# Attention: two heads take turns by groups of 512 queries, with their loads in quarters in that order

**Profile.** The page is one execution under the profiler, slowest core; times in us unless marked ns, Lnnn a source line. Parts: engine busy times, 40 slices in busy tenths (PEclk is TensorE's granted clock), DMA queues, the critical chain, the costliest instruction groups (busy, mean ns, idle before and its releaser), DMA issues. The chain is left out here.

```text
span 2435.6 us, 35128 instructions
## 1 busy us (share of the span) xinstructions
PE 2170.3 (89%) x11996; PEld 1857.5 (76%) x11997; DVE 1453.7 (60%) x1897; ACT 1226.3 (50%) x1724; POOL 820.9 (34%) x730
## 2 busy tenths in 40 slices
PE   4999999997799999998899929999999999999950
PEld 3788888886677787777788718888888888888850
DVE  6322323332688887887666576665567687666428
ACT  5321210111688888887434226664556666565523
POOL 1222122220566666665555401122122122121116
PEclk9999999999899999999899959999999999999985
DMA  4333321111633322221444357888688898896535
GB/s 164 121 113 112 106 76 44 44 39 42 192 96 79 79 61 64 57 59 28 165 147 138 118 214 261 288 299 287 208 288 302 293 382 294 291 363 210 149 95 242
DMA packets 173048, 402.45 MB, mean 165 GB/s; under 512 B 11808, under 2 KB 44576, under 8 KB 168864
## 3 DMA queue, kind: packets, MB, share of 16 engines
q1 hardware_dynamic: 151136, 332.47, 39.5%
q0 software_dynamic: 17712, 65.31, 10.8%
q10 hardware_dynamic: 4112, 3.55, 0.4%
HBM read 316.08 MB, written 85.21 MB: 165 GB/s over the span
## 5 line engine op out<-in xcount | busy, mean ns | idle before, releaser
L512 PE MATMUL p_proj_ps<-p_h_tr,p_w_hi 128*128 128x512 f32 x1536 | 478.5, 393 | 1.6 <-DVE p_qk_out L404 1.6
L726 POOL TENSOR_TENSOR a_share<-a_share,a_left 128x512 f32<-128x512 f32 (+2 forms) x320 | 333.6, 1047 | 208.9 <-DVE a_left L801 201.0
L512 PEld LDWEIGHTS p_proj_ps<-p_h_tr,p_w_hi 128*128 128x128 f32 x1536 | 285.2, 188 | 59.0 <-issue 2.3
L1638 DVE TENSOR_TENSOR e_w_lo<-w_raw,e_w_hi 128x1024 fp32r<-128x1024 f32 x256 | 296.0, 1218 | 34.6 <-ACT e_w_hi L1596 33.5
L512 PE MATMUL p_proj_ps<-p_h_tr,p_w_lo 128*128 128x512 f32 x768 | 299.4, 390 | 0.0
L1694 PE MATMUL e_half_ps<-e_w_hi,e_tok_tr 128*128 128x256 f32 x1536 | 280.4, 281 | 0.0
L801 DVE TENSOR_TENSOR_SCAN a_left<-a_keep,a_left,a_zero_ps 128x513 f32<-128x513 f32 x192 | 239.8, 1269 | 24.6 <-ACT a_keep L780 24.5
L1694 PE MATMUL e_out_ps<-e_w_hi,e_hid_tr 128*128 128x512 f32 x768 | 254.0, 402 | 0.0
L1694 PE MATMUL e_gate_ps<-gate_hi,e_tok_tr 128*128 128x512 f32 x768 | 250.9, 398 | 2.6 <-DVE e_tok_tr L1643 2.6
L1596 ACT CAST e_w_hi<-w_raw 128x2048 fp32r<-128x2048 f32 x128 | 237.3, 1908 | 27.7 <-DMA w_raw<-w_down_in 27.7
L1694 PEld LDWEIGHTS e_half_ps<-e_w_hi,e_tok_tr 128*128 128x128 f32 x1536 | 239.3, 189 | 2.2
(11 more groups left out here) (241 smaller groups left out, 4345.6 us busy)
## 6 DMA issues: line engine op xcount, KB each, us to landing
w_raw<-w_gate_in SPq DMA_DIRECT2D x32, 2048.0 KB, 10.2
w_raw<-w_up_in SPq DMA_DIRECT2D x32, 2048.0 KB, 13.3
w_raw<-w_down_in SPq DMA_DIRECT2D x32, 2048.0 KB, 13.4
qk_scratch<-p_qk_out SPq DMA_DIRECT2D x32, 512.0 KB, 3.5
p_w_raw<-w_in_in POOLq DMA_DIRECT2D x25, 512.0 KB, 4.4
even_heads<-qk_scratch SPq DMA_DIRECT2D x24, 512.0 KB, 10.6
p_region<-x_in SPq DMA_DIRECT2D x16, 512.0 KB, 4.3
v_scratch<-p_region SPq DMA_DIRECT2D x32, 256.0 KB, 3.0
```

What stands on the lines that cost most here:

```text
L512: last = pe.matmul(proj_ps[tg][:], w[parity][:, k, :], h[:, k, tg * BANK:(tg + 1) * BANK], start=n == 0, stop=n == len(terms) - 1)
L726: pool.tensor_tensor(share_now, share_now, left[n % E_BUFS][:, i, after], ALU.mult).then_inc(weighted, 1)
L1638: dve.tensor_tensor(quarter(lo[w], q), quarter(raw[w][0 if w == down else parity], q), quarter(hi[w], q).bitcast(F32), ALU.subtract).then_ ...
```

**Timings so far.**

| | us |
|---|---|
| median of 3 runs | 2437.14 |
| lowest and highest | 2434.86, 2438.79 |
| the profiled execution's own time | 2437.25 |
| its span in the profile | 2435.6 |
| PE busy | 2170.3 (89%) |
| DVE busy | 1453.7 (60%) |
| ACT busy | 1226.3 (50%) |
| POOL busy | 820.9 (34%) |

**Task.**

```python
SEQ, N_HEADS, HEAD_DIM, QBLK = 2048, 8, 64, 128

def block(args):                       # one block of 128 queries
    qblk, i = args
    z = jnp.einsum("bhqd,bhkd->bhqk", qblk.astype(jnp.float32), kf) * scale
    qpos = i * QBLK + jnp.arange(QBLK)
    mask = kpos[None, :] < qpos[:, None]
    log_keep = jnp.where(mask, jax.nn.log_sigmoid(-z), 0.0)
    suffix = lax.cumsum(log_keep, axis=3, reverse=True) - log_keep
    a = jnp.where(mask, jnp.exp(jax.nn.log_sigmoid(z) + suffix), 0.0)
    return jnp.einsum("bhqk,bhkd->bhqd", a, vf)

h = layer_norm(x, ln0_g, ln0_b)
proj = jnp.matmul(h, w_in[l])          # conv B, C, x | q | k | v
conv_out = cb * causal_short_conv(cc * cx, conv_w[l])
attn_out = stick_breaking_attention(q, k, v)
mixed = concatenate([rms_norm(conv_out, g_conv[l]), rms_norm(attn_out, g_attn[l])])
h = layer_norm(DEEPNORM_ALPHA * h + matmul(mixed, w_out[l]), ...)
h = layer_norm(DEEPNORM_ALPHA * h + moe(h, ...), ...)
```

**Change tried.** The order of (head, group) becomes: group 0 of heads 0 and 1, group 1 of heads 0 and 1, and so on; heads 2 to 7 are worked one after the other as before. The loads of heads 0 and 1 are cut into quarters of 512 tokens and issued in that order, each quarter with a semaphore of its own; the queries of the very first quarter are issued by ScalarE. The output stores follow the new order. Head 2 is loaded after head 0's last group, and head 3 after head 1's.

```diff
--- before.py
+++ after.py
@@ -593,7 +593,10 @@
 
 
 
-    steps = [(head, group, kb) for head in range(HEADS) for group in range(TG) for kb in range(group, -1, -1)]
+
+    order = ([(head, group) for group in range(TG) for head in range(2)] +
+             [(head, group) for head in range(2, HEADS) for group in range(TG)])
+    steps = [(head, group, kb) for head, group in order for kb in range(group, -1, -1)]
     n_steps = len(steps)
     n_pairs = 2 * n_steps
     QT = BANK // P
@@ -609,7 +612,7 @@
         return (2 * (n % 2) + i + 1) * P if diagonal(n) else BANK
 
     def group_of(n):
-        return TG * steps[n // 2][0] + steps[n // 2][1]
+        return order.index(steps[n // 2][0:2])
 
     def ends_group(n):
         return n % 2 == 1 and steps[n // 2][2] == 0
@@ -642,6 +645,7 @@
         out_ps = m_.ps("a_out_ps", [P, BANK])
         zero_ps = m_.ps("a_zero_ps", [P, BANK])
 
+        first_landed = [[m_.sem(f"a_first_landed{head}_{group}") for group in range(TG)] for head in range(2)]
         head_landed = [m_.sem(f"a_head_landed{i}") for i in range(2)]
         vals_landed = [m_.sem(f"a_vals_landed{i}") for i in range(2)]
         const_ready, hidden_ready = m_.sem("a_const_ready"), m_.sem("a_hidden_ready")
@@ -663,45 +667,61 @@
         fold_slots = [even_done + VALUE_LAG + 3 + late for late in (0, 3, 6, 9)]
         zero_row_ready, idle_cleared = m_.sem("a_zero_row_ready"), m_.sem("a_idle_cleared")
 
+        def load_keys(engine, head, part, tokens, landed):
+            k_rows = slice(D_ATTN + head * HEAD_DIM, D_ATTN + (head + 1) * HEAD_DIM)
+            rows = slice(part * HEAD_DIM, (part + 1) * HEAD_DIM)
+            engine.dma_start(keys[head % 2][rows, tokens].bitcast(F32), qk_dram[part, k_rows, tokens]).then_inc(landed, 16)
+
+        def load_queries(engine, head, part, tokens, landed):
+            q_rows = slice(head * HEAD_DIM, (head + 1) * HEAD_DIM)
+            rows = slice(part * HEAD_DIM, (part + 1) * HEAD_DIM)
+            for which, dst in enumerate((q_hi, q_lo)):
+                engine.dma_start(dst[head % 2][rows, tokens].bitcast(F32), qk_dram[which, q_rows, tokens]
+                                 ).then_inc(landed, 16)
+
+        def load_values(engine, head, tiles, landed):
+            engine.dma_start(vals[head % 2][:, tiles, :].bitcast(F32), v_dram[head, :, tiles, :]).then_inc(landed, 16)
+
         with nc.Block() as block:
 
             @block.sync
             def _(sp):
                 def stage_in(head):
                     b = head % 2
-                    k_rows = slice(D_ATTN + head * HEAD_DIM, D_ATTN + (head + 1) * HEAD_DIM)
-                    q_rows = slice(head * HEAD_DIM, (head + 1) * HEAD_DIM)
                     for part in range(2):
-                        rows = slice(part * HEAD_DIM, (part + 1) * HEAD_DIM)
-                        for dst, src in ((keys, qk_dram[part, k_rows, :]), (q_hi, qk_dram[0, q_rows, :]),
-                                         (q_lo, qk_dram[1, q_rows, :])):
-                            sp.dma_start(dst[b][rows, :].bitcast(F32), src).then_inc(head_landed[b], 16)
-                    sp.dma_start(vals[b][:].bitcast(F32), v_dram[head, :, :, :]).then_inc(vals_landed[b], 16)
-
-                stage_in(0)
-                stage_in(1)
+                        load_keys(sp, head, part, slice(0, SEQ), head_landed[b])
+                        load_queries(sp, head, part, slice(0, SEQ), head_landed[b])
+                    load_values(sp, head, slice(0, TILES), vals_landed[b])
+
+                for head, group in order[:2 * TG]:
+                    tokens, landed = slice(group * BANK, (group + 1) * BANK), first_landed[head][group]
+                    for part in range(2):
+                        load_keys(sp, head, part, tokens, landed)
+                        if (head, group) != (0, 0):
+                            load_queries(sp, head, part, tokens, landed)
+                    load_values(sp, head, slice(group * QT, (group + 1) * QT), landed)
                 sp.dma_start(row_gain[:], g_mix).then_inc(row_gain_landed, 16)
                 sp.dma_start(w_raw[:], w_out.rearrange("(k p) n -> p k n", p=P)).then_inc(w_landed, 16)
-                for head in range(HEADS):
-                    for group in range(TG):
-                        g = TG * head + group
-                        row = D_CONV + head * HEAD_DIM
-                        sp.wait_ge(out_ready, g + 1)
-                        sp.dma_start(mixed_dram[row:row + HEAD_DIM, group * BANK:(group + 1) * BANK],
-                                     head_out[g % 2][:]).then_inc(out_sent[g % 2], 16)
-                        if head == HEADS - 1 and group == 0:
-
-                            sp.wait_ge(out_sent[0], 16 * (TG * (HEADS - 1) // 2 + 1))
-                            for tile in range(2):
-                                sp.dma_start(ch_raw[tile][:], mixed_dram[:, tile * P:(tile + 1) * P].rearrange(
-                                    "(k p) t -> p k t", p=P)).then_inc(ch_landed[tile], 16)
-                    if head == 0:
-
-                        sp.wait_ge(zero_row_ready, 1)
-                        sp.dma_start(h1_dram[SEQ:SEQ + P, :], zero_row[:]).then_inc(idle_cleared, 16)
-                        sp.dma_start(sum_dram[SEQ:SEQ + P, :], zero_row[:, 0:D]).then_inc(idle_cleared, 16)
-                    if head + 2 < HEADS:
-                        stage_in(head + 2)
+                for g, (head, group) in enumerate(order):
+                    row = D_CONV + head * HEAD_DIM
+                    sp.wait_ge(out_ready, g + 1)
+                    sp.dma_start(mixed_dram[row:row + HEAD_DIM, group * BANK:(group + 1) * BANK],
+                                 head_out[g % 2][:]).then_inc(out_sent[g % 2], 16)
+                    if head == HEADS - 1 and group == 0:
+
+                        sp.wait_ge(out_sent[0], 16 * (TG * (HEADS - 1) // 2 + 1))
+                        sp.wait_ge(out_sent[1], 16 * (TG * (HEADS - 1) // 2))
+                        for tile in range(2):
+                            sp.dma_start(ch_raw[tile][:], mixed_dram[:, tile * P:(tile + 1) * P].rearrange(
+                                "(k p) t -> p k t", p=P)).then_inc(ch_landed[tile], 16)
+                    if group == TG - 1:
+                        if head == 0:
+
+                            sp.wait_ge(zero_row_ready, 1)
+                            sp.dma_start(h1_dram[SEQ:SEQ + P, :], zero_row[:]).then_inc(idle_cleared, 16)
+                            sp.dma_start(sum_dram[SEQ:SEQ + P, :], zero_row[:, 0:D]).then_inc(idle_cleared, 16)
+                        if head + 2 < HEADS:
+                            stage_in(head + 2)
                 sp.wait_ge(idle_cleared, 32)
 
             @block.gpsimd
@@ -728,6 +748,8 @@
 
             @block.scalar
             def _(act):
+                for part in range(2):
+                    load_queries(act, 0, part, slice(0, BANK), first_landed[0][0])
                 act.preload_act_table_set("sigmoid_and_others")
                 act.wait_ge(const_ready, 2)
                 act.copy(hidden[:], hidden_f[:]).then_inc(hidden_ready, 1)
@@ -844,8 +866,11 @@
                 def scores(n):
                     head, group, kb = steps[n // 2]
                     b, w = head % 2, width(n, 1)
-                    if group == 0 and n % 2 == 0:
-                        pe.wait_ge(head_landed[b], 6 * 16 * (head // 2 + 1))
+                    if head < 2:
+                        if starts_group(n):
+                            pe.wait_ge(first_landed[head][group], 7 * 16)
+                    elif group == 0 and n % 2 == 0:
+                        pe.wait_ge(head_landed[b], 6 * 16 * (head // 2))
                     if n >= Z:
                         pe.wait_ge(keep_ready, n - Z + 1)
                     for i in range(2):
@@ -875,8 +900,8 @@
                     head, group, kb = steps[n // 2]
                     b, g, first = head % 2, group_of(n), (n % 2) * PAIR
                     if starts_group(n):
-                        if group == 0:
-                            pe.wait_ge(vals_landed[b], 16 * (head // 2 + 1))
+                        if group == 0 and head >= 2:
+                            pe.wait_ge(vals_landed[b], 16 * (head // 2))
                         if g >= 1:
                             pe.wait_ge(out_ready, g)
                     if plain(n):
```

**Predicted.** PE works in one fixed order, so a score waiting for a load stops the whole attention stage. A 13 us third-head wait less 3.5 us kept at the opening made 9.5 us slower: 2446 us, range 2439 to 2452.

**Effect.** Change in run time: +0.62%.

| | before | changed |
|---|---|---|
| median, us | 2437.14 | 2451.18 |
| lowest and highest of 5 runs, us | 2433.6, 2438.79 | 2450.19, 2453.45 |
| ratio to before, 95% interval | | 1.0062 [1.0047, 1.0076] |
| span of the profiled execution, us | 2435.6 | 2451.8 |

The changed kernel is 14.0 us slower by the medians. The forecast was 2446 us, slower, with a range up to 2452.

What follows compares the result with a forecast made beforehand.

Steps and rivals of the forecast that it cites:

- The first score comes 10 us earlier, at 609.5: Opening of the attention stage: first group needs 1 MB instead of 3 MB, at 200 GB/s; 10 us gained.
- The pipeline then runs as before, 18.2 us to the first output: Opening: outputs follow the first score by 18.2 us, then groups of two and four pairs take 5.3 and 13.5 us.
- The store of the first group lands near 653 and holds the third output; 3.5 of the 10 us remain: Opening: store queued behind output weights landing about 651.4; third output wants its buffer at 646.5, so 6.5 us go.
- Head 2's loads come 13 us late: Passage to the third head: loads take 21 us after head 0's end, wanted after 7.9 us; PE stops 13 us.
- The sum: Whole kernel: 13 us lost at the third head less 3.5 us kept at the opening, 9.5 us slower.
- The way to the other side, loads at 400 GB/s: Third head's loads at 400 GB/s: it waits about 3 us, opening keeps up to 10 us, time 2430 us.

**Why the prediction was right in direction and short in size.**

The main cause of the slowdown is the wait for head 2's loads. They overwrite the buffers of head 0, and SyncE issues them behind head 0's last store. By turns, only one more group, head 1's last, is left then. PE stood still for 14.9 us ahead of head 2's first score, and the interval between the outputs around it grew from 26.8 to 42.6 us. With head 0's last group moved ahead of head 1's third, and nothing else changed, the kernel took 2436.95 us instead of 2451.18: the time of before (2437.14).

The steps of the prediction, one by one:

- **The first score comes 10 us earlier, at 609.5.** Right: 610.23 instead of 619.69, since the first quarter needs 1 MB instead of 3. That part is real: with the quarter loads in the old order of heads the kernel took 2429.41 us, where the kernel before took 2436.76 beside it.
- **The pipeline then runs as before, 18.2 us to the first output.** It took 21.3. The sum never asked when the second quarter lands: head 1's first scores, those of the third pair, waited 3.2 us for it, until 617.08. The traces put the whole loss there: these scores came 6.9 us after the very first one instead of 3.4, and from them to the first output it was 14.5 us instead of 14.8. The 3.1 us cost nothing in the end, by the next step.
- **The store of the first group lands near 653 and holds the third output; 3.5 of the 10 us remain.** The mechanism was right, and a size was off: the store held VectorE until 655.97. That landing is a fixed point in time, set by the queue and not by the pipeline, so it takes whatever the pipeline has gained by then: by the old pace the third output would have come at 610.23 + 18.2 + 5.3 + 13.5 = 647.2, VectorE stood idle for it from 649.2, and it came at 655.97. At the old pace from the old first score it would have come at 656.7. So 0.7 us remained, and 0.2 after the fourth group, where 3.5 were forecast. What was mis-sized is the queue: the sum let the weights land at 651.4 as before, but cut into quarters the loads went more slowly (138 to 218 GB/s in their first ten microseconds), and loads and weights ended 4 us later, near 655.5. With the weights loaded behind two stores the kernel took 2445.51 us, 5.7 less. The Trainium skill, "DMA: Bandwidth & Descriptors", section "Two DMAs through the same engine are not ordered", says that within one queue of a DMA engine descriptors start in order. The trace agrees: the store was issued just behind the weights, at 638.5, and VectorE's wait for it ended at 655.97, just behind their landing at 655.5; with the weights behind it, it held nobody.
- **Head 2's loads come 13 us late.** The mechanism was right and its size was short: 15.8 us. The loads took 22.3 us from head 0's end (736.99 to 759.32) instead of 21.0, and were wanted 7.4 us after it instead of 7.9, which gives the wait of 14.9 us. The remaining 0.9 us came after the wait, when PE restarted at the lower clock. The loads' rate was forecast well: 202 to 227 GB/s in most slices, where before it was 202 to 214. Of the 22.3 us, 3.0 belong to two stores of zero rows ahead of them: with those behind the loads the kernel took 2447.46 us.
- **The sum.** 13 - 3.5 = 9.5 us were forecast. The traces have 15.8 at head 2 and 0.2 left of the opening, about 15.5 in all, and the medians differ by 14.0; the profiled execution of the changed kernel was the slowest of its five (2453.45 us). The step that failed is the size of what the store leaves of the opening: 3.5 us were forecast and 0.2 remained, since the weights landed near 655.5 instead of 651.4 and the store held VectorE until 655.97 instead of 653. The wait of the third head was undersized beside it, 13 us instead of 15.8. The two make up the error of the sum, 3.3 and 2.8 us.
- **The way to the other side, loads at 400 GB/s,** did not happen. For that case the prediction had the third head wait about 3 us, the opening keep its 10 us, and the time be 2430. But by its own terms a third head that hardly waits leaves only the 3.5 us of the opening, and the runs say the same: with that wait alone gone the kernel took 2436.95 us, and only with the weights also loaded behind two stores 2428.33, 8.4 less than the kernel before beside it. That this is close to the 2430 does not bear out the condition.

The turns brought nothing that the runs can tell from zero. The gain over before comes from the quarter loads: with them in the old order of heads the kernel took 2429.41 us, and by turns without the two waits 2428.33, and the intervals of the two, 0.9953 to 0.9978 and 0.9948 to 0.9976 of before, overlap almost wholly.

That ScalarE issued the first queries mattered little: with SyncE issuing them too, the kernel took 2451.6 us, as with the change, its third output at 656.04, again set by the store. The Trainium skill, "Trainium Kernel Development and Optimization", section "Key Constraints", says that DMAs issued from several engines share the same 16 DMA engines, and that this saves only the issue time. The runs do not go against it: ScalarE's four issues took 2.5 us, and without them the first score came 9.3 us after the first issue, where the kernels with them had 8.0 to 9.3, so that a saving, if there was one, was smaller than those 2.5 us.

**What to carry to other kernels.**

When two streams that share double buffers are made to take turns, look at when each buffer is released, not only at when its first user starts: both buffers then come free late and together, and the next load has only the tail of the other stream to hide behind. Here moving one group (head 0's last ahead of head 1's third) gave the hidden time back. And whenever work is brought forward, check every store that a later buffer reuse waits for against what is queued in front of it: a big load with a distant user belongs behind the first stores.

**What the runs showed of the hardware.**

After the 14.9 us without work PE restarted at a granted clock of 0.50, the lower of its two levels. Windows of the changed kernel (us, PE busy, granted clock, DMA share, GB/s):

```profile
740.00:744.00 4.00, 4.00 (x28) 1.00 1.02 272
744.00:748.00 4.00, 0.39 (x4) 1.00 1.02 211
748.00:752.00 4.00, 0.00 (x0) 0.63 1.02 217
752.00:756.00 4.00, 0.00 (x0) 0.50 1.02 209
756.00:760.00 4.00, 0.68 (x3) 0.50 0.95 281
760.00:764.00 4.00, 4.00 (x20) 0.66 0.02 8
764.00:768.00 4.00, 4.00 (x33) 1.00 0.00 0
```

Eight transposes took 1.93 us at 760.66 and 1.03 at 742.42. What the restart costs differs from kernel to kernel: with the weights behind two stores PE restarted at 752.62, the granted clock was 0.50 until 756 and 0.60 in 756 to 758, and the interval around the wait was 43.5 us instead of 42.6. At the opening, an early start with a gap in it had PE at the lower level for longer than a late start without one: before, the first score came at 619.69 and the clock was 0.93 in 624 to 626 us; changed, it came at 610.23, and the clock was 0.50 up to 622 and 0.81 in 622 to 624, twelve us later. Bringing the first matmul forward by 9.5 us thus brought full speed forward by only about 2. The kernel with head 0's last group moved has the same opening, and there the clock was 0.95 in 614 to 616, in the gap, 0.50 again in 618 to 620, and 1.00 from 622.
